# Mamba-2 heads of an encoder trunk: a mask of 256 columns, one Silu visit for two groups, and weight halves rounded by GpSimd

## The edit

The mask of a spread no longer has the 128 columns of zeros between its two triangles: the matmul that adds it takes 256 columns and writes the first and third block of the bank. The high halves of gate weights that ScalarE made during the heads are made by GpSimd, behind its sum of the same head. ScalarE's Silu of groups 0 and 1 is done in one visit at head 18, group 2 stays at head 26; GpSimd's gate products move from heads 12, 20 and 28 to heads 19, 21 and 28; the squares of groups 0 and 1 are both taken at head 22.

```diff
@@ spread (TensorE)
                         mm(o, pick[:, h:h + 1].to_broadcast([P, P]), s_row[:, st * P:(st + 3) * P], True, False)
-                        last = mm(o, mask[:, 3 * P:4 * P], mask[:, 0:3 * P], False, True)
+                        diagonal, masks = (v.rearrange("p (b i) -> p b i", b=3)[:, 0:3:2, :] for v in (o, mask[:, 0:3 * P]))
+                        last = mm(diagonal, mask[:, 3 * P:4 * P], masks, False, True)
@@ make_mask (VectorE; the counts waited for go from 4 and 8 to 3 and 6)
-                dve.tensor_scalar(mask[:, P:2 * P], upper, 0.0, None, ALU.mult).then_inc(SEM["masked"], 1)
@@ heads (ScalarE)
-                    split_half(at[("sz", 0, 0)] + h // 2 + 2, h % 2)
-                    if h > SR and h % SR == 2:
-                        group_gate(h // SR - 1)
-                    if h > SR and h % SR == 6:
+                    if h == 2 * SR + 2:
+                        group_gate(0)
+                        group_gate(1)
+                    if h == 3 * SR + 2:
+                        group_gate(2)
+                    if h > 2 * SR and h % SR == 6:
+                        if h < 3 * SR:
+                            group_squares(0)
                         group_squares(h // SR - 1)
@@ behind the heads (ScalarE)
                 roots(slice(SG - 1, SG), 2)
+                act.wait_ge(hi_ready, 2 * at[("so", 2)])
@@ heads (GpSimd)
+            def high_half(n, hf):
+
+                if hf == 0:
+                    pool.wait_ge(landed[n % RING], 16 * (n // RING + 1))
+                pool.wait_ge(half_used, 2 * n + hf + 1 - SPLIT)
+                pool.tensor_copy(w_part[0][:, (2 * n + hf) % SPLIT, :], ring[:, n % RING, hf * 512:(hf + 1) * 512]).then_inc(hi_ready, 1)
+
+            pool.wait_ge(hi_ready, 2 * at[("sz", 0, 2)])
             for h in range(SH):
                 pool.wait_ge(SEM["s_e"], h + 1)
                 e = s_E[:, h % 2]
                 pool.tensor_tensor(e[:, :, 0, :], e[:, :, 0, :], e[:, :, 2, :], ALU.add).then_inc(SEM["s_sum"], 1)
+                high_half(at[("sz", 0, 0)] + h // 2 + 2, h % 2)
                 if h % SR == 1:
                     skip(h // SR)
-                if h > SR and h % SR == 4:
-                    g = h // SR - 1
+                if h in (2 * SR + 3, 2 * SR + 5, 3 * SR + 4):
+                    g = {2 * SR + 3: 0, 2 * SR + 5: 1, 3 * SR + 4: 2}[h]
                     pool.wait_ge(SEM["s_y"], 2 * (g + 1))
```

More of the change, by code:

```diff
@@ L530, in gdn @@
                     if h == 0:
-                        pe.wait_ge(SEM["masked"], 4)
+                        pe.wait_ge(SEM["masked"], 3)
                     spread_row(PS[h % 2], h).then_inc(SEM["g_bc"], 1)
@@ L702, in ssd @@
                 pe.wait_ge(SEM["s_cumsb"], 1)
-                pe.wait_ge(SEM["masked"], 8)
+                pe.wait_ge(SEM["masked"], 6)
                 def spread(h):
```

## What the kernel has to compute

```python
def _mixer_ssd(h, w_in, conv_w, conv_b, a_log, dt_bias, d_skip, norm_w, w_out):
    Bsz, T, _ = h.shape
    G, R, P, N = SSD_GROUPS, SSD_HEADS // SSD_GROUPS, SSD_HEADDIM, SSD_STATE   # 4, 8, 64, 128
    proj = h @ w_in
    z = proj[..., :SSD_INNER]
    ...
    y = (_ssd_scan(xs, dt[:, :, 0], a[0], bm, cm)
         + _flip(_ssd_scan(_flip(xs), _flip(dt[:, :, 1]), a[1], _flip(bm), _flip(cm))))
    y = y + d_skip.astype(jnp.float32).reshape(G, R, 1) * xs.astype(jnp.float32)
    y = y.reshape(Bsz, T, G, R * P) * jax.nn.silu(z.astype(jnp.float32)).reshape(Bsz, T, G, R * P)
    y = _rmsnorm(y, norm_w.reshape(G, R * P))
    return y.reshape(Bsz, T, SSD_INNER).astype(h.dtype) @ w_out
```

## Where the time went without the edit

| what | before |
|---|---|
| median of 3 runs | 2129.42 us |
| profiled execution | 2131.4 us |
| its span | 2129.6 us |
| TensorE busy, whole span | 2085.3 us (98%) |
| GpSimd busy, whole span | 1033.8 us (49%) |
| chain of waits through the heads, TensorE from | 1161.45 us |
| ScalarE table load in a Silu visit (two a visit) | 1283 ns |
| Silu of 128 x 512 | 624 ns |
| ScalarE high half, in the heads | 652 ns |
| weighing of a head on VectorE, least / median / most | 674 / 692 / 1779 ns |

### One profiled run, no edit

One profiled execution on the slowest core, in us unless ns is written; L12 is line 12 of the kernel. 1 busy time (PEld: TensorE's weight loads), 2 busy tenths in 40 slices (PEclk: granted clock), 3 DMA queues, 4 the chain that ended last, 5 costly groups with the idle time before them and its releaser, 6 DMA issues.

```text
span 2129.6 us, 46196 instructions
## 1 busy us (share of the span) xinstructions
PE 2085.3 (98%) x14416; PEld 1919.6 (90%) x14416; DVE 1495.8 (70%) x3363; ACT 1295.5 (61%) x2621; POOL 1033.8 (49%) x831
## 2 busy tenths in 40 slices
PE   7999899999999999999999999999999999999998
PEld 6989899999999988888899878999999998888886
DVE  4776429947888577777767672499388885777776
ACT  6765555577777544444477775656777774444444
POOL 5751578887777400000067448788877772000000
PEclk9999999999999999999999999999999999999999
DMA  5520355555545566666645235555555556666664
GB/s 167 160 69 21 99 159 171 185 169 165 153 156 157 193 190 194 192 193 195 190 138 160 89 89 188 159 178 177 180 155 150 156 158 188 195 190 195 190 196 148
DMA packets 94162, 343.68 MB, mean 161 GB/s; under 512 B 10720, under 2 KB 10784, under 8 KB 93696
## 3 DMA queue, kind: packets, MB, share of 16 engines
q1 hardware_dynamic: 92880, 338.21, 51.2%
q0 software_dynamic: 912, 4.07, 0.6%
q10 hardware_dynamic: 288, 0.34, 0.1%
HBM read 341.53 MB, written 1.05 MB: 161 GB/s over the span
## 4 chain that ended last, share of the span: by engine, by line
PE 83%; POOL 8%; issue 4%; ACT 2%; DVE 1%; DMA 1%; POOLq 0%; DVEq 0%; SPq 0%; ACTq 0%
PE bank L374 81%; POOL w_lo L1958 8%; DMA ring<-in_gdn_qkv 1%; ACT w_hi L1553 0%; PE bank L554 0%; ACT arena L1553 0%; ACT arena L1580 0%; DVE arena L1117 0%; PE bank L476 0%; PE bank L766 0%; PE bank L636 0%; ACT hT_hi L1553 0%; PE bank L408 0%; DVE arena L1145 0%; PE bank L651 0%
## 5 line engine op out<-in xcount | busy, mean ns | idle before, releaser
L1958 POOL TENSOR_TENSOR w_lo<-ring,w_hi 128x512 fp32r<-128x512 f32 x744 | 948.2, 1298 | 621.5 <-ACT w_hi L1553 612.2
L1553 ACT ACTIVATE w_hi<-ring 128x512 fp32r<-128x512 f32 x1280 | 800.9, 629 | 519.2 <-PE bank L374 510.5
L374 PE MATMUL bank<-hT_hi,w_hi 128*128 128x256 f32 x2688 | 771.7, 287 | 8.7 <-DVE hT_lo L974 4.4
L374 PE MATMUL bank<-hT_hi,w_lo 128*128 128x256 f32 x2688 | 760.6, 283 | 0.0
L374 PE MATMUL bank<-hT_lo,w_hi 128*128 128x256 f32 x2688 | 756.8, 283 | 0.0
L374 PEld LDWEIGHTS bank<-hT_hi,w_hi 128*128 128x128 f32 x2688 | 516.3, 192 | 15.0 <-POOL w_lo L1958 7.3
L1019 DVE TENSOR_TENSOR w_lo<-ring,w_hi 128x512 fp32r<-128x512 f32 x536 | 378.1, 705 | 197.1 <-ACT w_hi L1553 189.6
L374 PEld LDWEIGHTS bank<-hT_hi,w_lo 128*128 128x128 f32 x2688 | 516.4, 192 | 0.0
L374 PEld LDWEIGHTS bank<-hT_lo,w_hi 128*128 128x128 f32 x2688 | 514.7, 192 | 0.1
L374 PE MATMUL bank<-w_hi,p_ag_hi 128*128 128x512 f32 x1024 | 398.4, 389 | 0.0
L374 PE MATMUL bank<-w_lo,p_ag_hi 128*128 128x512 f32 x1024 | 398.4, 389 | 0.0
(11 more groups left out here) (266 smaller groups left out, 2090.5 us busy)
## 6 DMA issues: line engine op xcount, KB each, us to landing
ring<-in_peer_u SPq DMA_DIRECT2D x256, 512.0 KB, 3.5
ring<-in_peer_v SPq DMA_DIRECT2D x256, 512.0 KB, 3.7
ring<-in_peer_wq SPq DMA_DIRECT2D x32, 512.0 KB, 3.5
ring<-in_gdn_qkv SPq DMA_DIRECT2D x24, 512.0 KB, 3.6
ring<-in_ssd_xbc SPq DMA_DIRECT2D x24, 512.0 KB, 3.5
ring<-in_ssd_z SPq DMA_DIRECT2D x16, 512.0 KB, 3.5
ring<-in_ssd_out SPq DMA_DIRECT2D x16, 512.0 KB, 3.5
ring<-in_gdn_z SPq DMA_DIRECT2D x8, 512.0 KB, 3.5
```

Source lines behind the costliest of these rows:

```text
L374: return pe.matmul(o, w, r, start=first, stop=last)
L1553: return act.activation(o, i, ACT.Copy, scale=scale)
L1958: pool.tensor_tensor(w_part[1][:, s, :], ring[:, n % RING, hf * 512:(hf + 1) * 512], w_part[0][:, s, :].bitcast(F32), ALU.subtract).then_i ...
```

## Forecast, written ahead of the run

The prediction took TensorE to bound the heads, with a chain over ScalarE, GpSimd and VectorE only behind the last. Its terms, -3.5 - 1 + 4 + 2.5 = +2 us, gave 2131 us, range 2125 to 2137.

## Timing with the edit

The kernel needs nearly the same time, 0.27% more.

| | before | after |
|---|---|---|
| median of 10 runs, same chip | 2129.32 us | 2135.44 us |
| ratio, 95% interval | | 1.0027, 1.0019 to 1.0035 |
| profiled execution | 2131.4 us | 2136.33 us |
| span of the profile | 2129.6 us | 2134.5 us |
| heads: first exponential to first transposition behind them | 98.1 us | 104.9 us |

The kernel is 6 us slower, and all of it arises in the heads and in the 11 us behind them. The three stages are worked out from starts in the timeline and the chain of waits. They matter because the start of the heads itself lies anywhere from 1156.0 to 1160.1 us in the profiles of this study, before anything of the change has run but its mask: whole spans carry that difference, the length of the heads doesn't. In the second stage the granted clock of TensorE was 0.70 before and 0.61 after.

The account below looks back on a forecast made before the run.

Parts of the forecast that it names:

- Two buffers allow a chain of 4.4 us over two heads of 2.62 us each: In the heads: exponentials, sum, cast, low half and weighing grow to about 4.4 us, which two buffers allow.
- about 3 us of slack: In the heads: the slack against which the prediction counted the waiting of TensorE that the bursts cause.
- The 44.43 us that it read: In the heads before the change: the stretch where the chain of waits runs on TensorE alone, about 2.7 us a head.
- its first burst: Head 18: four Silus and two table loads take 5.06 us, so head 19's exponentials come 3.8 us late.
- 3.5 to 4 us of waiting: TensorE waits this long after the visit at head 18 and GpSimd's gate products at heads 19 and 21.
- 2 to 3 us around heads 26 to 31: Late heads: 2 to 3 us more waiting on TensorE, since the bursts no longer fit.
- The mask of 256 columns: Mask matmul on TensorE: 128 columns fewer save about 0.055 us each, 3.5 us over sixty-four, all on the path.
- The gain at the last head: Tail behind the last head: ScalarE's lost work gives perhaps 1 us on the path.
- The sum of +2 us: Whole kernel: -3.5 for the mask, -1 at the last head, +4 and +2.5 of waiting, giving 2131 us.
- 4 + 2.5 us of waiting forecast: TensorE in the heads: 4 us waiting behind the merged visit at head 18, 2.5 us around heads 26 to 31.

## Review

### Why the direction was right and the size was not

**What was measured, and the main cause.** The change made the kernel 6 us slower (ratio 1.0027, 1.0019 to 1.0035). The main cause is that GpSimd's cast, and the low half that needs it, stand in front of each head's weighing on VectorE. They lengthen a loop that two buffers close: a head's exponentials, GpSimd's sum, the weighing, and the exponentials of the head two further on, which overwrite the same buffer. Shown by order alone: with the Silu visits left where they were, moving the weighing in front of the low half took the kernel from 2137.65 to 2127.83 us, with the same casts on GpSimd; with the merged visit the same swap gave 2129.65 us, level with the kernel before (ratio 0.9999, 0.9990 to 1.0008). Not shown is how much of these gains is the cast alone: the low half stood in front of the weighing in the kernel before too, and no run weighed first without the casts. "Heads" below means the time from the first head's first exponential to the first transposition behind the heads.

**Two buffers allow a chain of 4.4 us over two heads of 2.62 us each: this step failed.** The fit is there in a quiet turn, with other numbers; what failed is the conclusion that it left room, about 3 us of slack by the prediction, for the bursts. A quiet turn of the loop after the change, in the timeline (start us, us, engine line op; in brackets the idle time before it and who ended it). L1792 is the first exponential, L2050 the sum, L2043 the cast, L1020 the low half, L1286 the weighing:

```profile
1165.86 0.47 ACT L1792 ACTIVATE arena<-bank,small 128x256 f32<-128x256 f32 x1 [1.54 <-DVE arena L1286]
...
1167.29 0.94 POOL L2050 TENSOR_TENSOR arena<-arena 128x256 f32<-128x256 f32 x1 [0.38 <-ACT arena L1795]
1167.55 1.23 DVE L1286 TENSOR_TENSOR arena<-arena 128x512 f32<-128x512 f32 x1
1168.18 1.07 POOL L2043 CAST w_hi<-ring 128x512 fp32r<-128x512 f32 x1
...
1169.28 0.69 DVE L1020 TENSOR_TENSOR w_lo<-ring,w_hi 128x512 fp32r<-128x512 f32 x1 [0.50 <-POOL w_hi L2043]
1169.89 0.69 DVE L1286 TENSOR_TENSOR arena<-arena 128x512 f32<-128x512 f32 x1
...
1170.67 0.48 ACT L1792 ACTIVATE arena<-bank,small 128x256 f32<-128x256 f32 x1 [0.44 <-DVE arena L1286]
```

It takes 4.81 us. One head costs TensorE 2.87 us now, from one head's spread to the next in the same view, so two heads 5.74 us:

```profile
1165.37 0.34 PE L374 MATMUL bank<-p_ag_hi,pick 128*128 128x384 f32 x1
...
1168.24 0.34 PE L374 MATMUL bank<-p_ag_hi,pick 128*128 128x384 f32 x1
```

The prediction's 2.7 us a head before the change, and its 2.62 us after, were too low. The 44.43 us that it read hold 268 matmuls, and at 18 a head these are 14.9 heads of 2.98 us.

In the kernel before, the cast (L1553) ran on ScalarE beside GpSimd's sum (L2037), and the low half (L1019) ended 0.55 us behind the sum; the same view:

```profile
1170.22 0.48 ACT L1795 ACTIVATE arena<-bank,small 128x256 f32<-128x256 f32 x1
1170.57 0.64 ACT L1553 ACTIVATE w_hi<-ring 128x512 fp32r<-128x512 f32 x1
1170.78 0.73 POOL L2037 TENSOR_TENSOR arena<-arena 128x256 f32<-128x256 f32 x1 [2.08 <-ACT arena L1795]
1171.25 0.81 DVE L1019 TENSOR_TENSOR w_lo<-ring,w_hi 128x512 fp32r<-128x512 f32 x1 [0.80 <-ACT w_hi L1553]
...
1171.98 0.68 DVE L1286 TENSOR_TENSOR arena<-arena 128x512 f32<-128x512 f32 x1
```

From the end of the exponentials to the end of the weighing it took 1172.66 - 1170.70 = 1.96 us there, and 1170.58 - 1167.22 = 3.36 us after the change (the chain puts the end of the last exponential at 1166.85 + 0.37). So 1.4 us a head went into the loop, and only 0.9 us per two heads (5.74 - 4.81) were left to recover from the bursts that were there all along: the skip product (two of 1.43 us), the gate products (two of 1.6 to 1.7 us), the copies out of PSUM. With the skip at head 1 the exponentials of head 4 started 5.92 us behind those of head 2. Over all 32 heads the stretch from the exponentials' end to the weighing's has a median of 3.2 us before and 4.5 us after; with the 1.45 us of the exponentials and the hand-over to them, that is a turn of some 5.9 us (an estimate), no shorter than TensorE's two heads. The prediction checked the chain against a quiet pair of heads and looked for bursts only at the merged visit.

**The merged visit: its first burst right in place, its part in the loss misjudged.** The prediction put 3.5 to 4 us of waiting at heads 18 to 25 and 2 to 3 us around heads 26 to 31. Beside the kernel before, the exponentials fell back by 3.9 us from head 18 to 24, and TensorE idled 4.4 us between 1205 and 1237 us (heads 17 to 25). From head 24 to 31 they fell back by 2.7 us, but 2.4 us of that had come by head 26, in a stretch at half clock (below), and TensorE idled only 0.2 us from 1237 us to the last exponentials: the waiting forecast there didn't come. And with the visits put back where they had been, the heads took 106.3 us against 104.9 us with the merged visit: with the cast in the loop, the bursts of before cost as much.

Without the cast it is otherwise. With the casts back on ScalarE and only mask and merged visit changed, the kernel took 2133.27 us against 2126.72 us for the mask alone, 6.5 us more. With mask and casts alone it took 2137.65 us, 10.9 us more, and with all three 8.7 us more. So each of the two costs time by itself and they don't add up, as where both use up the same slack. The cast is called the main cause because it costs more by itself, and because order alone gave 5.8 of the 8.7 us back with the merged visit in place; taking the cast out and leaving the visit gave back only 2.2 us. Where time is lost in a trace didn't say which part of the change lost it; the runs without each part did.

**The mask of 256 columns: right in sign, less certain in size.** Its step is 0.12 us instead of 0.17 us as forecast. Alone it gave 3.3 us by the medians (0.9 to 4.7 us), but only 1.2 us of heads in its profile, where TensorE now waits 0.8 us in 25.

**What the heads add up to.** Mask -1.2 us, cast with the visits of before +9.4 us, merged visit on top -1.4 us: 6.9 us, from 98.1 to 104.9 us. The order of the terms matters; the other way round the merged visit has +3.3 us and the cast +4.7 us, or +5.0 and +3.1 us by a second profile of the same kernel with ScalarE's casts.

**The fall of the clock was not priced.** After five waits of 0.6 to 1.2 us from head 19 on (1216 to 1234 us), TensorE's clock fell to half, the last of them in the midst of it. Windows of the changed kernel (us, busy us and instructions of PE, PEld, DVE, ACT, POOL, granted clock, DMA share, GB/s):

```profile
1229.00:1231.00 2.00, 1.36 (x8) 1.17 (x8) 1.90 (x3) 1.18 (x5) 1.31 (x3) 0.88 0.09 35
1231.00:1237.00 6.00, 4.86 (x15) 3.97 (x15) 2.49 (x4) 2.18 (x7) 1.88 (x3) 0.50 0.31 87
1237.00:1240.00 3.00, 3.00 (x19) 2.71 (x18) 2.29 (x3) 0.88 (x4) 2.52 (x4) 0.94 0.00 0
```

0.50 is 1.2 GHz of 2.4 GHz. The gate's matmuls followed each other in 0.43 us instead of 0.23, and the eight of a head took 1.92 us instead of 1.00: some 2.5 us as an estimate (0.9 us plus eight steps of 0.2 us). With the narrow mask alone the granted clock was 1.00 throughout that stretch.

**The gain at the last head was half of that forecast.** From the last exponentials to the first transposition it took 7.0 us instead of 7.6, 0.6 us less and not 1.

**What the sum missed.** The sum of +2 us was some 4 us short. Windows over the heads, before and after, in the same columns:

```profile
1160.06:1258.14 98.08, 93.57 (x560) 83.80 (x559) 67.85 (x87) 78.62 (x191) 47.96 (x46) 1.00 0.32 101
1157.82:1262.77 104.95, 94.19 (x560) 82.70 (x559) 72.54 (x87) 59.74 (x157) 73.07 (x78) 0.96 0.30 94
```

TensorE idled 4.5 us before (98.08 - 93.57) and 10.8 us after: 6.3 us more, close to the 4 + 2.5 us of waiting forecast. That agreement is in part luck, since the waiting forecast around heads 26 to 31 didn't come, and about as much came early instead: TensorE idled 2.4 us of the first 42.18 us of the heads, against 0.5 us before. TensorE's busy time should have fallen by the mask's 3.5 us, but rose by 0.6 us. So some 4 us of busy time came that no term held: 2.5 us of it are the estimate for the half clock above, and the rest is not taken apart.

### What to carry to other kernels

Before work is moved to an engine with idle time, put it into the loop that its buffers close, and compare that loop's length with the pace of the bottleneck together with the bursts that the loop already absorbs: 19 us less ScalarE work made this kernel slower mainly because 1.4 us a head went into a two-buffer loop. When a helper's output is not needed until later, issue it behind what the loop waits for; swapping the weighing and the low half on VectorE gave back about 6 us here, and 9.8 us with the Silu visits left as they were. A bottleneck engine's short wait may also cost its clock, so price both.

### What was not expected of the hardware

- VectorE and GpSimd held each other up. The weighing takes 0.68 us alone; begun at 1167.55 us, 0.26 us behind a GpSimd sum, it took 1.23 us and ended 0.55 us after the sum did, and the cast behind it took 1.07 us instead of 0.61. The Trainium skill's page "SBUF — State Buffer", section "Who interferes with whom", says that a VectorE instruction with two SBUF inputs and a GpSimd instruction that reads SBUF contend for one pair of ports, and that the one that begins first keeps it for its whole length. The trace agrees to within 0.13 us: by that rule the whole 0.68 us would come after the sum's end, and 0.55 us did.
- The same wait of 1.75 us, in two runs of one program, was followed by half clock for about 3.5 us in one and 7 us in the other, with the exponentials of the first 24 heads alike within 0.05 us. What sets the length was not tried.
